# Sample attention in two groups of four, key products on VectorE from PSUM, low parts on GpSimd, and gate units and value rounds among the heads

## The chip, the cores and the metric

One core of one Trainium2 chip runs the whole program in one launch. The core has five instruction streams that matter here: TensorE (PE, with its weight loads shown as PEld), VectorE (DVE), ScalarE (ACT), GpSimd (POOL) and SyncE (SP), the queue from which most transfers are issued. The metric is the device time of one execution in microseconds (us). Within a profile, times are counted from the start of the span.

## What is computed

A two-layer decoder step for 256 prompt rows and 8 sample rows, which share all weights. The change touches layer 0 only. Cut to that layer:

```python
z = rmsnorm(x, norm_g) @ w_in                       # 1024 -> 3584 columns: qa ka va qb kb vb gb, 512 each
qa, ka, va, qb, kb, vb, gb = split(z)
qa, ka, qb, kb = rope(qa), rope(ka), rope(qb), rope(kb) * 64 ** -0.5
# mixer A: prompt rows attend causally among themselves;
# each sample attends its 1024 cached keys (8 pages of 128, by a page table) and its own key:
gate = einsum('bhd,bnhd->bhn', qa, mean of the keys of each block of 256)   # 4 blocks
sel = the 3 blocks with the largest gate
oa = softmax over the selected blocks and the own key (qa . k / 8) @ values
# mixer B: retention, 8 heads, with a state s0 per sample: o = (q k^T * decay) v + q s ; s_new = g s0 + k^T v
ob = head_rmsnorm(ob, ret_g) * silu(gb)
x = x + concat(oa, ob) @ w_out
```

After it come a gated ConvFFN, layer 1 (an mLSTM) and a second ConvFFN.

## The kernel before

**Orders.** Every engine has one program, written out by hand: `@block.sync` (L306), `@block.gpsimd` (L460), `@block.scalar` (L610), `@block.vector` (L1045) and `@block.tensor` (L1551). An engine runs its rows in that order and waits on semaphores; no scheduler moves anything. What stands behind a waiting row waits too.

**The input projection.** `z` is kept turned (columns on partitions) as 28 tiles `z0[:, u]` of 128 columns and 264 rows, one "unit" each. `unit` (L1569 to L1571) is 24 matmuls: each weight tile is split into a high part `w_hi` (ACT, L629) and a low part `w_lo` (DVE, L1061), and a unit adds high by high, high by low and low by high in one PSUM bank. Weights come in pairs of units ("raws", 1 MB) into a ring of four; SP's `load_raw` (L318) waits until the low parts of the raw it overwrites are made. `w_lo` is made three units ahead (LOOK). Units 0 to 7 and 12 to 19 are roped: ACT evacuates them (L687), PE swaps halves (L1640), POOL multiplies by cosines (L509), DVE multiplies the swapped bank by sines (L1108) and adds (L1111). The others ("straight") are evacuated by DVE, times `rstd` (L1124). A table of jobs lets PE turn tiles back into rows (L1612, L1614) and broadcast the eight sample queries to all partitions (L1602, evicted to SBUF by ACT, L682) after given units.

**Cached keys.** 32 pairs of key pages (0.5 MB each) come into a ring of four `kv` buffers (SP, L332). POOL multiplies each pair by the broadcast query in SBUF (L498), DVE sums over the 64 channels of a head (L1116) into `sc_all`. From unit 10 a pair goes to each unit, and the rest is spread over the heads. Before each group of four pairs SP reads page numbers into registers.

**The heads.** After unit 27 a loop over 8 heads does the prompt's attention and retention. Per head PE makes scores (`attn_s` L1649), turns the probabilities (L1656), multiplies by values (L1662 to L1664) and does the retention's scores (L1680); DVE masks and takes maxima (L1144 to L1148), ACT exponentiates, scales and evicts (L715 to L733).

**After the heads.** All 64 rows (8 samples by 8 heads) of the sample's scores are turned (PE L1713), DVE chooses blocks (L1196 to L1212), ACT exponentiates (L783), DVE normalizes (L1223 to L1226), PE turns them back (L1760, L1764) and ACT evicts `pts` (L787). Then come the own values (L1789) and eight `v_round`s (L1784), each 16 matmuls over four samples and two pages of values, with the retention state's updates (L1733, whose operand POOL makes, L521), the sample's retention outputs (L1743) and the squares for the head norm (L1752) between them. Then DVE and ACT do the head norm (L1241, L1074 to L1076, L1246, L1250), DVE makes three low parts of the output weights (L1061) and picks the diagonal (L1258), PE gathers it (L1805) and the output projection begins.

**Queues of transfers.** SP issues weights, key pages and value pages. POOL's queue loads the retention state `s0` (1 MB) near the program's start; ACT's queue stores the new one.

Of the kernel before, what the change touches and what calls it, by code (L numbers as in the profile page):

```python
# [21 lines left out]
P = 128  # L22
# [3 lines left out]
NB = 8  # L26
# [38 lines left out]
JOBS_AFTER = {5: [("t", "qa", 2)], 6: [("b", 0)], 7: [("b", 1)], 8: [("b", 2)], 9: [("b", 3)],  # L65
# [7 lines left out]
STRAIGHT = [u for u in range(28) if u not in ROPED]  # L73
# [41 lines left out]
def build(nc, consts, x_prompt, x_sample, cache_k, cache_v, page_table, state_ret, state_mlstm_C, state_mlstm_n,  # L115
# [4 lines left out]
    with ExitStack() as ctx:  # L120
# [22 lines left out]
        x = sbuf(ctx, "x", [P, KT, T])  # L143
        sq = sbuf(ctx, "sq", [P, KT, T])
# [7 lines left out]
        convb = [sbuf(ctx, f"convb{l}", [P, NB, 2, FT]) for l in range(2)]  # L152
        rstd = sbuf(ctx, "rstd", [P, T])
# [5 lines left out]
        with ExitStack() as st:  # L159
# [3 lines left out]
            kv = [sbuf(st, f"kv{i}", [P, 2, 512]) for i in range(4)]  # L163
            smx = [sbuf(st, f"smx{i}", [P, 384]) for i in range(2)]
            ptt = [sbuf(st, f"ptt{i}", [P, 384]) for i in range(2)]
            rmk = [sbuf(st, f"rmk{i}", [P, 384]) for i in range(2)]
            sc_all = sbuf(st, "sc_all", [P, NPAGE, NB, H])
            s0 = sbuf(st, "s0", [P, 4, NB, DA])
# [11 lines left out]
        qb = [sqf[:, 512 * i:512 * i + 512] for i in range(4)]  # L180
        prow = sqf[0:64, 0:PAST]
# [15 lines left out]
        with ExitStack() as st:  # L197
# [5 lines left out]
            pick3 = sbuf(st, "pick3", [64, 8], F32R)  # L203
# [12 lines left out]
        def as_pair(two_pages):  # L216
# [4 lines left out]
        v_home = [raw_pairs[0:4], raw_pairs[4:8], kv, w_pairs[0:4], w_pairs[4:8],  # L221
                  act_pairs + [tok["ka"], as_pair(zf[:, 20 * T:20 * T + 1024])], kv, raw_pairs[4:8]]

        def v_landed(n, s):

            if n in (2, 6):
                return sem(f"kv_landed{s}"), 32 * (9 + n // 6)
            if n in (0, 1, 7):
                return sem("v_raw_landed"), 384 if n == 7 else 256
            return sem("v_far_landed"), 384 if n == 5 else 256  # L230
# [28 lines left out]
        def evacuated(u):  # L259

            if u in ROPED:
                return sem("roped_raw"), ROPED.index(u) + 1
            return sem("evac_done"), STRAIGHT.index(u) + 1

# [12 lines left out]
        y_bank = {(0, 0): 4, (0, 1): (E_DN1 + 4) % RING, (1, 0): 5, (1, 1): 6, (2, 0): (E_DN1 + 5) % RING, (2, 1): (E_DN1 + 6) % RING}  # L277

# [33 lines left out]
        def _(sp):  # L312
# [9 lines left out]
            def page_pair(j, cache, freed):  # L322
# [5 lines left out]
                if freed is not None:  # L328
                    sp.wait_ge(*freed)
                for t in range(2):  # L330
                    row = pages[0][2 * (j % 4) + t]
                    sp.dma_start(kv[j % 4][:, t, :], cache[0, bass.ds(row, 1)].rearrange("o p h d -> p (o h d)")  # L332
                                 ).then_inc(sem(f"kv_landed{j % 4}"), 16)

            def k_pages(j):

                page_pair(j, cache_k, (sem("k_reduced"), j - 3) if j >= 4 else None)
# [3 lines left out]
            def v_pair(n, s, *freed):  # L341
# [8 lines left out]
                for t in range(2):  # L350
                    row = picked[0][2 * s + t]
                    sp.dma_start(v_home[n][s][:, t, :], cache_v[0, bass.ds(row, 1)].rearrange("o p h d -> p (o h d)")  # L352
                                 ).then_inc(v_landed(n, s)[0], 16)

            for half in range(2):
                sp.dma_start(x_tok[:, :, 512 * half:512 * half + 512],
                             x_prompt[0].rearrange("(t p) n -> p t n", p=P)[:, :, 512 * half:512 * half + 512]
                             ).then_inc(sem(f"x_landed{half}"), 16)
            for n in range(14):
                load_raw(n, w_in0[:, :, 256 * n:256 * n + 256])  # L360
                if n == 4:
                    sp.wait_ge(sem("pages_landed"), 16)
                    for j in range(4):
                        k_pages(j)
                if n >= 10:
                    k_pages(2 * n - 16)
                    k_pages(2 * n - 15)
            for i in range(20):
                k_pages(12 + i)

                if i < 8:
                    v_pair(i // 4, i % 4, ("lo_ready", 22 + 2 * (i // 2)))
                elif i < 16:
                    v_pair(3 + (i - 8) // 4, i % 4, ("mm_done", 25 + (i - 8) // 2))
            v_pair(5, 0, ("mm_done", 28))
            v_pair(5, 1)
            v_pair(5, 2, ("stored", 64))
            v_pair(5, 3, ("jobs_out", len(JOBS)))
            for s in range(4):
                v_pair(2, s, ("k_reduced", 29 + s))  # L380
# [4 lines left out]

            out0_raw(0, 2)
            out0_raw(1, 4)
            for s in range(4):
                v_pair(7, s, ("v_used", 5 + s))
            for s in range(4):  # L390
                v_pair(6, s, ("v_used", 9 + s))
            out0_raw(2, 30)
            out0_raw(3, 32)
# [47 lines left out]
            sp.wait_ge(sem("q_b"), 2 * NB)  # L441
# [20 lines left out]
        def _(pool):  # L462
# [12 lines left out]
            for b in range(NB):  # L475
                pool.dma_start(s0[:, :, b, :], state_ret[0, b].rearrange("(c q) d e -> (q d) c e", q=2)
                               ).then_inc(sem("s0_landed"), 16)

# [13 lines left out]
            def k_mult(j):  # L492

                b = j // 4
                if j % 4 == 0:
                    pool.wait_ge(sem("jobs_out"), JOBS.index(("b", b)) + 1)
                pool.wait_ge(sem(f"kv_landed{j % 4}"), 32 * (j // 4 + 1))
                G.tensor_tensor(kv[j % 4][:], kv[j % 4][:], qb[b % 4].unsqueeze(1).to_broadcast([P, 2, 512]),  # L498
                                ALU.mult).then_inc(sem("k_mult"), 1)

            for u in range(28):
                if u in ROPED:
                    r = ROPED.index(u)
                    pool.wait_ge(*evacuated(u))
                    if r == 0:
                        pool.wait_ge(sem("dve_step"), 5)
                    if r >= 2:
                        pool.wait_ge(sem("roped"), r - 1)
                    G.tensor_tensor(rmk[r % 2][:, 0:T], z0[:, u, :], cos, ALU.mult).then_inc(sem("cos_prod"), 1)  # L509
                if u >= 8:  # L510
                    k_mult(u - 8)
            for j in range(20, 32):
                k_mult(j)


            pool.wait_ge(sem("k_mult"), 32)
            pool.wait_ge(sem("jobs_out"), len(JOBS))
            for h in range(H):
# [9 lines left out]
            G.tensor_tensor(z0[:, 24:28, :], z0[:, 24:28, :], z0[:, 8:12, :], ALU.mult).then_inc(sem("ob_gated"), 1)  # L528
# [1560 lines left out]
```

## Time and profile before

| what | us |
|---|---|
| runs | 894.96, 900.22, 899.88 (median 899.88) |
| profiled execution, device time | 895.82 |
| its span | 894.0 |
| input projection, first unit to end of unit 23 | 19.3 to 126.3 |
| units 24 to 27 and the way into the heads | 126.3 to 149.6 |
| heads (first turn of probabilities to last product) | 149.6 to 201.1 |
| sample softmax and first state updates | 201.1 to 216.3 |
| value rounds to the squares | 216.3 to 252.5 |
| head norm to the output projection | 252.5 to 272.5 |
| output projection to the end | 272.5 to 894.0 |

The profile is of one execution. A row of the windows gives, for one stretch, the busy time of each engine, the mean granted TensorE clock as a share of the full one, and what the transfers moved. A row of the timeline gives start, duration, engine, line, operation and tiles, and in brackets how long the engine sat idle before it and what released it. A line's own view gives the least, median and greatest duration of its instructions.

### The profile page before, as it was taken

The numbers are of one execution on the slowest core, as the hardware profiler recorded it, in microseconds if no ns is written. First come the engines' busy times: TensorE is split into PE (matmuls) and PEld (weight loads), VectorE is DVE, ScalarE is ACT, GpSimd is POOL, SyncE is SP. The second block draws the span as 40 slices with busy tenths as digits, with TensorE's granted clock in tenths as the row PEclk, the third lists the DMA queues.
The fourth block names the chain that finished last, engine by engine and source line by source line (L and its number), as shares of the span: only waits on it lengthen the run. The fifth ranks groups of instructions, "written<-read, shape, count | busy, mean of one in ns | idle before, by whom it ended". The sixth has DMA issues, their size and how long they took to land.

```text
span 894.0 us, 16943 instructions
## 1 busy us (share of the span) xinstructions
PE 822.7 (92%) x6158; PEld 745.5 (83%) x6158; DVE 607.4 (68%) x924; ACT 425.4 (48%) x714; POOL 260.0 (29%) x230
## 2 busy tenths in 40 slices
PE   4899985896959999999999999979979999999997
PEld 3888884572419999999999999967679999999996
DVE  3578987555064798888556656759876988887453
ACT  3534332333043655555445533576455655555443
POOL 6145974651011232222100000172223322222010
PEclk9999997556677999999999999999989999999997
DMA  9946667870944465553566666525536655544531
GB/s 277 319 132 194 218 209 274 312 252 22 294 140 134 158 217 182 173 176 118 170 192 180 187 186 188 140 73 154 169 104 204 220 186 174 174 152 136 184 130 49
DMA packets 153925, 159.83 MB, mean 179 GB/s; under 512 B 10800, under 2 KB 135356, under 8 KB 153854
## 3 DMA queue, kind: packets, MB, share of 16 engines
q1 hardware_dynamic: 145568, 153.21, 53.3%
q10 hardware_dynamic: 7438, 4.21, 1.7%
q0 software_dynamic: 864, 1.68, 0.7%
q8 instruction: 34, 0.56, 0.3%
q14 instruction: 21, 0.17, 0.1%
HBM read 150.76 MB, written 8.50 MB: 178 GB/s over the span
## 4 chain that ended last, share of the span: by engine, by line
PE 76%; DVE 9%; SPq 4%; ACT 3%; DMA 3%; issue 3%; POOL 1%; ACTq 0%; DVEq 0%; POOLq 0%
PE bank L1569 21%; PE bank L1570 21%; PE bank L1571 21%; DVE w_lo L1061 2%; PE bank L1784 2%; DMA w_raw<-in_ab_w_in 2%; SPq L352 1%; DVE sc_all L1116 1%; SPq L332 1%; ACT w_hi L629 1%; PE bank L1743 1%; DMA kv<-in_cache_k 1%; PE bank L1916 1%; POOL kv L498 1%; SPq L346 1%
## 5 line engine op out<-in xcount | busy, mean ns | idle before, releaser
L1061 DVE TENSOR_TENSOR w_lo<-w_raw,w_hi 128x1024 fp32r<-128x1024 f32 (+2 forms) x230 | 295.6, 1288 | 94.0 <-ACT w_hi L629 93.7
L629 ACT ACTIVATE w_hi<-w_raw 128x1024 fp32r<-128x1024 f32 (+2 forms) x230 | 227.5, 992 | 250.2 <-PE bank L1571 237.0
L1569 PE MATMUL bank<-actB_hi,w_hi 128*128 128x264 f32 x704 | 200.4, 285 | 1.4 <-DVE actB_lo L1067 1.4
L1570 PE MATMUL bank<-actB_lo,w_hi 128*128 128x264 f32 x704 | 199.5, 283 | 0.0
L1571 PE MATMUL bank<-actB_hi,w_lo 128*128 128x264 f32 x704 | 199.3, 283 | 0.0
L1569 PE MATMUL bank<-actA_hi,w_hi 128*128 128x264 f32 x624 | 185.1, 297 | 8.3 <-DVE w_lo L1061 5.4
L1570 PE MATMUL bank<-actA_lo,w_hi 128*128 128x264 f32 x624 | 180.4, 289 | 0.0
L1571 PE MATMUL bank<-actA_hi,w_lo 128*128 128x264 f32 x624 | 180.0, 288 | 0.0
L1569 PEld LDWEIGHTS bank<-actA_hi,w_hi 128*128 128x128 f32 x624 | 121.2, 194 | 16.1 <-issue 12.4
L1569 PEld LDWEIGHTS bank<-actB_hi,w_hi 128*128 128x128 f32 x704 | 132.6, 188 | 1.8 <-DVE actB_lo L1067 1.6
L1570 PEld LDWEIGHTS bank<-actB_lo,w_hi 128*128 128x128 f32 x704 | 132.7, 188 | 0.1
L1571 PEld LDWEIGHTS bank<-actB_hi,w_lo 128*128 128x128 f32 x704 | 132.0, 187 | 0.0
L1570 PEld LDWEIGHTS bank<-actA_lo,w_hi 128*128 128x128 f32 x624 | 121.3, 194 | 0.3
L1571 PEld LDWEIGHTS bank<-actA_hi,w_lo 128*128 128x128 f32 x624 | 120.6, 193 | 0.0
L1570 PE MATMUL bank<-hff_lo,w_hi 128*128 128x264 f32 x352 | 100.1, 284 | 0.0
L1569 PE MATMUL bank<-hff_hi,w_hi 128*128 128x264 f32 x352 | 100.0, 284 | 0.0
L1571 PE MATMUL bank<-hff_hi,w_lo 128*128 128x264 f32 x352 | 100.0, 284 | 0.0
L547 POOL TENSOR_TENSOR ffg<-ffg,fft 128x264 f32<-128x264 f32 x44 | 56.7, 1288 | 113.0 <-ACT fft L840 109.9
L498 POOL TENSOR_TENSOR kv<-kv,sq 128x1024 f32<-128x1024 f32 x32 | 81.1, 2541 | 27.0 <-DMA kv<-in_cache_k 27.0
L490 POOL TENSOR_TENSOR sq<-sq 128x264 f32<-128x264 f32 x27 | 27.1, 1004 | 185.3 <-ACT sq L638 184.6
L1571 PEld LDWEIGHTS bank<-hff_hi,w_lo 128*128 128x128 f32 x352 | 66.4, 189 | 0.0
L1569 PEld LDWEIGHTS bank<-hff_hi,w_hi 128*128 128x128 f32 x352 | 66.1, 188 | 0.0
(353 smaller groups left out, 1114.9 us busy)
## 6 DMA issues: line engine op xcount, KB each, us to landing
w_raw<-in_ffn_w SPq DMA_DIRECT2D x44, 1024.0 KB, 5.1
kv<-in_cache_k SPq DMA_DIRECT2D x64, 256.0 KB, 3.8
w_raw<-in_c_w_in SPq DMA_DIRECT2D x16, 1024.0 KB, 5.7
w_raw<-in_ab_w_in SPq DMA_DIRECT2D x14, 1024.0 KB, 6.3
w_raw<-in_ffn_w SPq DMA_DIRECT2D x16, 768.0 KB, 4.4
w_raw<-in_ffn_w SPq DMA_DIRECT2D x16, 640.0 KB, 4.1
w_raw<-in_cache_v SPq DMA_DIRECT2D x24, 256.0 KB, 4.6
v_far<-in_cache_v SPq DMA_DIRECT2D x16, 256.0 KB, 5.0
```

Of the source, the lines that this page charges most:

```text
L332: sp.dma_start(kv[j % 4][:, t, :], cache[0, bass.ds(row, 1)].rearrange("o p h d -> p (o h d)")).then_inc(sem(f"kv_landed{j % 4}"), 16)
L346: picked[0] = nc.values_load_multi_w_load_instructions(rows, engines=[mybir.EngineType.SP], min_val=0, max_val=NPOOL - 1)[1]
L352: sp.dma_start(v_home[n][s][:, t, :], cache_v[0, bass.ds(row, 1)].rearrange("o p h d -> p (o h d)")).then_inc(v_landed(n, s)[0], 16)
L490: G.tensor_tensor(sq[:, 0, :], sq[:, 0, :], sq[:, k, :], ALU.add).then_inc(sem("sq_added"), 1)
L498: G.tensor_tensor(kv[j % 4][:], kv[j % 4][:], qb[b % 4].unsqueeze(1).to_broadcast([P, 2, 512]), ALU.mult).then_inc(sem("k_mult"), 1)
L547: G.tensor_tensor(ffg[s][:], ffg[s][:], fft[s][:], ALU.mult).then_inc(sem("gated"), 1)
L629: A(whi[u % RING][:, 0:nk, :], raw[pair_of(u) % RING][:, 0:nk, first_col(u):first_col(u) + P], ACT.Copy).then_inc(sem("hi_ready"), 1)
L1061: V.tensor_tensor(wlo[u % RING][:, 0:nk, :], raw[pair_of(u) % RING][:, 0:nk, first_col(u):first_col(u) + P], whi[u % RING][:, 0:nk, :].bit ...
L1569: M(bank[b][:, 0:T], hi[:, k, :], src[0][:, k0 + k, :], start=first and k == 0, stop=False)
L1570: M(bank[b][:, 0:T], hi[:, k, :], src[1][:, k0 + k, :], start=False, stop=False)
L1571: ins = M(bank[b][:, 0:T], lo[:, k, :], src[0][:, k0 + k, :], start=False, stop=last and k == nk - 1)
L1784: ins = M(v_out(g, s), pts[:, page, 8 * b:8 * b + 8], v_home[n][s][:, t, :], start=False, stop=page == NPAGE - 1)
```

## The change

- **Key products.** `k_step(j)` on DVE multiplies a pair of key pages by the query and sums the pair before it. The query is no longer copied to SBUF: PE broadcasts it by one fp32r matmul (high and low parts of the query stacked in `q2`) into a PSUM bank that DVE reads. The ring `kv` has six buffers instead of four, two of them lying where `s0` goes later. Steps 0 to 21 stand among units 7 to 23 by a table (`K_FROM`), the rest two to a head.
- **GpSimd** makes the low parts of units 3 to 27, multiplies by the cosines and does the rope's addition. Later it multiplies the gates by `rstd`.
- **ACT** evacuates all 28 units. Turned `va` and `vb` get `rstd` as a per-partition scale. One bank, not two, takes the swapped halves.
- **Units 24 to 27** (the gates) move from before the heads to among heads 0 to 2.
- **Sample softmax in two groups** of four samples (32 rows). Group 0 is turned behind units 22 and 23, chosen by DVE in head 0, exponentiated in head 1, normalized in head 2, turned back in head 4; its own values and value rounds 0 to 3 stand in heads 5 to 8. Group 1 is turned in heads 6 and 7 and chosen behind the last head's norm.
- **Transfers.** `s0` is loaded by SP once all key pairs are reduced; the new state is stored by SP. Value pages have other buffers.
- **Tail.** Two of the low parts of the output weights stand ahead of the diagonal, the third behind it.

```diff
+QUERY_AFTER = {6: 0, 9: 1, 12: 2, 16: 3, 20: 4, 21: 5}
+QUERY_BANK = (3, 7, 3, 7, 3, 7, 4, 7)
+KRING = 6
+K_FROM = [0] * 8 + [1, 2, 3, 5, 6, 7, 9, 10, 11, 12, 13, 14, 15, 16, 19, 21, 22]
+K_LOADED = {4: 6, 10: 7, 11: 9, 12: 12, 13: 15}
+U_LATE = 24
...
             for n in range(14):
                 load_raw(n, w_in0[:, :, 256 * n:256 * n + 256])
...
-                if n >= 10:
-                    k_pages(2 * n - 16)
-                    k_pages(2 * n - 15)
...
+                for j in range(loaded, K_LOADED.get(n, loaded)):
+                    k_pages(j)
+                loaded = K_LOADED.get(n, loaded)
+            for r, upto in enumerate((20, 23, 26, 29)):
...
+                for j in range(loaded, upto):
+                    k_pages(j)
+                loaded = upto
+                for s in range(2 * (r % 2), 2 * (r % 2) + 2):
+                    v_pair(r // 2, s, ("lo_ready", 22 + 2 * r))
...
+            def split_lo(u):
...
+                G.tensor_tensor(wlo[u % RING][:], raw[u // 2 % RING][:, :, first_col(u):first_col(u) + P],
+                                whi[u % RING][:].bitcast(F32), ALU.subtract).then_inc(sem("lo_ready"), 1)
...
             for u in range(28):
+                if u + LOOK < 28:
+                    split_lo(u + LOOK)
...
+                if u - 1 in ROPED:
+                    rope_add(u - 1)
                 if u in ROPED:
...
+                    rope_cos(u)
...
+            def k_step(j):
+
+                if j < KPAIRS:
+                    b = j // 4
+                    dve.wait_ge(sem("q_b"), b + 1)
+                    dve.wait_ge(sem(f"kv_landed{j % KRING}"), 32 * (j // KRING + 1))
+                    V.tensor_tensor(kv[j % KRING][:], kv[j % KRING][:], bank[QUERY_BANK[b]][:, :].unsqueeze(1).to_broadcast([P, 2, 512]),
+                                    ALU.mult).then_inc(sem("k_mult"), 1)
+                if j:
+                    dve.wait_ge(sem("k_mult"), j)
+                    V.tensor_reduce(sc_all[:, 2 * ((j - 1) % 4):2 * ((j - 1) % 4) + 2, (j - 1) // 4, :],
+                                    kv[(j - 1) % KRING][:].rearrange("p t (h d) -> p t h d", h=H), AX, ALU.add).then_inc(sem("k_reduced"), 1)
...
-            for n in range(LOOK):
+            dve.wait_ge(sem("lo_ready"), U_OUT0)
+            for n in range(2):
                 split_lo(U_OUT0 + n)
```

The rows below are the programs' own, in order. DVE, in the input projection: before, a low part of the weights (L1061) stands in every unit, with the sum of a key pair (L1116) behind the rope's two rows or the evacuation.

```order
L1116 TENSOR_REDUCE sc_all<-kv2 128x2x8
L1061 TENSOR_TENSOR w_lo0<-w_raw0,w_hi0 128x1024
L1108 TENSOR_TENSOR smx0<-bank4,cst 128x264
L1111 TENSOR_TENSOR z0<-smx0,rmk0 128x264
L1116 TENSOR_REDUCE sc_all<-kv3 128x2x8
L1061 TENSOR_TENSOR w_lo1<-w_raw0,w_hi1 128x1024
L1108 TENSOR_TENSOR smx1<-bank5,cst 128x264
```

The changed program, DVE at units 12 to 14 (`kv` is the ring of key pairs, `bank7` and `bank3` hold a query, `bank4` the swapped halves):

```order
L1184 TENSOR_TENSOR dgs<-cst,sm 8x64
L1172 TENSOR_TENSOR kv0<-kv0,bank7 128x1024
L1176 TENSOR_REDUCE sc_all<-kv5 128x2x8
L1164 TENSOR_TENSOR smx0<-bank4,cst 128x264
L1172 TENSOR_TENSOR kv1<-kv1,bank7 128x1024
L1176 TENSOR_REDUCE sc_all<-kv0 128x2x8
L1172 TENSOR_TENSOR kv2<-kv2,bank3 128x1024
L1176 TENSOR_REDUCE sc_all<-kv1 128x2x8
```

The low parts and the rope's addition are gone from DVE, and the sine product (L1164) of a roped unit stands behind a key product that waits for its pages. GpSimd at units 12 to 14, after the change (before, a unit here was a cosine product L509 and a key product L498):

```order
L505 TENSOR_TENSOR w_lo3<-w_raw3,w_hi3 128x1024
L516 TENSOR_TENSOR rmk0<-z0,cst 128x264
L505 TENSOR_TENSOR w_lo0<-w_raw0,w_hi0 128x1024
L523 TENSOR_TENSOR z0<-smx0,rmk0 128x264
L516 TENSOR_TENSOR rmk1<-z0,cst 128x264
L505 TENSOR_TENSOR w_lo1<-w_raw0,w_hi1 128x1024
```

A unit now holds a low part of the weights, an addition and a cosine product. PE behind the last head's products, before (L1713 to L1764 are the turns of the softmax, L1723 and L1733 the retention state, L1789 the own values, L1784 a value round):

```order
L1713 MATMUL bank4<-cst,sc_all 64x128 x4
L1713 MATMUL bank5<-cst,sc_all 64x128 x4
L1717 MATMUL bank7<-ones,dgs 64x1
L1723 MATMUL bank3<-tok_vb,z0 64x64 x16
L1733 MATMUL bank0<-sq,tks_kb 64x512 x2
L1733 MATMUL bank1<-sq,tks_kb 64x512 x2
L1760 MATMUL bank7<-cst,sm 8x64
L1764 MATMUL bank6<-cst,sq 128x64 x8
L1789 MATMUL bank6<-tks_va,dgp 8x512 x4
L1789 MATMUL bank7<-tks_va,dgp 8x512 x4
L1784 MATMUL bank6<-w_raw2,pts 8x512 x2
```

PE inside head 5, after the change (L1799 turns probabilities, L1792 makes scores, L1805 multiplies by values, L1823 is the retention's score, L1733 the own values and L1743 a value round):

```order
L1799 MATMUL bank6<-cst,smx0 128x128 x3
L1792 MATMUL bank2<-z0 128x128
L1793 MATMUL bank2<-z0 128x256
L1805 MATMUL bank0<-ptt1,tok_va 64x128
L1823 MATMUL bank5<-z0 128x256
L1824 MATMUL bank5<-z0 128x128
L1733 MATMUL bank7<-tks_va,dgp 8x512 x4
L1743 MATMUL bank7<-w_raw2,pts 8x512 x2
L1743 MATMUL bank7<-w_raw3,pts 8x512 x2
```

The own values and the first value round of group 0 stand between the retention's scores of one head and its products for an earlier one.

## Rows read from the trace of the kernel before

**Rows 1.** The page: its span, and the chain that ended last, by engine
```profile
span 894.0 us, 16943 instructions
...
PE 76%; DVE 9%; SPq 4%; ACT 3%; DMA 3%; issue 3%; POOL 1%; ACTq 0%; DVEq 0%; POOLq 0%
```
**Rows 2.** Windows: stretch, busy us of each engine, granted clock, transfers' share, GB/s
```profile
0.00:19.30 19.30, 6.83 (x25) 3.92 (x26) 6.05 (x14) 5.50 (x9) 14.41 (x28) 1.00 0.95 270
19.30:126.30 107.00, 100.80 (x692) 89.51 (x693) 86.83 (x89) 47.99 (x77) 58.85 (x31) 0.98 0.67 224
126.30:149.60 23.30, 14.64 (x121) 13.71 (x119) 18.21 (x23) 5.99 (x16) 11.86 (x6) 0.88 0.70 251
149.60:201.10 51.50, 45.81 (x173) 32.90 (x174) 27.42 (x50) 19.42 (x61) 30.09 (x14) 0.52 0.79 269
201.10:216.30 15.20, 7.71 (x61) 4.50 (x60) 11.64 (x26) 4.98 (x15) 4.10 (x4) 0.76 0.10 32
216.30:252.50 36.20, 34.90 (x251) 13.59 (x252) 1.87 (x4) 4.65 (x4) 4.46 (x3) 0.68 0.65 204
252.50:272.50 20.00, 8.51 (x56) 5.13 (x54) 13.45 (x22) 7.73 (x11) 0.00 (x0) 0.69 0.49 157
```
**Rows 3.** Windows of a few us, among the heads and among the value rounds
```profile
180.00:190.00 10.00, 10.00 (x35) 7.21 (x35) 7.62 (x15) 4.20 (x15) 9.65 (x5) 0.50 0.66 216
...
222.00:226.00 4.00, 2.75 (x14) 0.38 (x6) 0.75 (x1) 0.00 (x0) 1.79 (x2) 0.92 0.42 128
```
**Rows 4.** Lines: line, operation, shapes, count | busy us, mean ns | idle: PE's query broadcasts
```profile
L1602 PE MATMUL bank<-tks_qa,cst 8*128 8x512 f32 x16 | 9.0, 639 | 0.0
```
**Rows 5.** Timeline: a row of POOL and one of DVE at units 18 and 19
```profile
106.85 2.55 POOL L498 TENSOR_TENSOR kv<-kv,sq 128x1024 f32<-128x1024 f32 x1
```
```profile
108.23 2.24 DVE L1061 TENSOR_TENSOR w_lo<-w_raw,w_hi 128x1024 fp32r<-128x1024 f32 x1
```
**Rows 6.** Single lines: duration in ns (least/median/greatest), first and last start
```profile
L498 POOL TENSOR_TENSOR kv<-kv,sq x32: 2337/2378/3388, 59.7 to 187.2; 128x1024 f32<-128x1024 f32 x32
```
```profile
L509 POOL TENSOR_TENSOR rmk<-z,cst x16: 746/762/1749, 32.4 to 109.4; 128x264 f32<-128x264 f32 x16
```
```profile
L1116 DVE TENSOR_REDUCE sc_all<-kv x32: 1197/1208/1221, 72.9 to 190.5; 128x16 f32<-128x1024 f32 x32
```
```profile
L1469 DVE TENSOR_TENSOR prod<-cs,bank x16: 677/680/682, 605.0 to 644.4; 128x512 f32<-128x512 f32 x16
```
**Rows 7.** Transfers on SP: times issued, KB each, median us from issue to landing
```profile
kv<-in_cache_k SPq DMA_DIRECT2D x64, 256.0 KB, 3.8
...
w_raw<-in_ab_w_in SPq DMA_DIRECT2D x14, 1024.0 KB, 6.3
```
**Rows 8.** Timeline of SP between a value pair and the next key pair
```profile
140.94 1.81 SPq L352 DMA_DIRECT2D w_raw<-in_cache_v  x2
145.54 0.85 SPq L332 DMA_DIRECT2D kv<-in_cache_k  x2
150.74 0.86 SPq L352 DMA_DIRECT2D v_far<-in_cache_v  x2
```
**Rows 9.** Timeline of DVE: a head's mask, and the choice of blocks (first, one slow, last)
```profile
146.59 0.54 DVE L1144 TENSOR_TENSOR smx<-bank,cst 128x384 f32<-128x384 f32 x1
```
```profile
202.89 1.21 DVE L1196 TENSOR_REDUCE sm<-sq 64x4 f32<-64x1024 f32 x1 [0.40 <-ACT sq L771]
...
205.85 1.01 DVE L1204 TENSOR_SCALAR sm<-sm 64x2 f32<-64x2 f32 x1
...
210.55 0.22 DVE L1212 TENSOR_SCALAR sm<-sm 64x4 f32<-64x4 f32 x1
```
**Rows 10.** Windows for single lines: the value rounds L1784 alone
```profile
216.30:252.50 36.20, 17.98 (x96) 2.77 (x96) 0.68 0.65 204
```
**Rows 11.** Timeline of DVE ahead of the output projection
```profile
263.59 3.49 DVE L1061 TENSOR_TENSOR w_lo<-w_raw,w_hi 128x1024 fp32r<-128x1024 f32 x3
```
**Rows 12.** Line L1713, PE's turn of the sample's scores
```profile
L1713 PE MATMUL bank<-cst,sc_all x8: 272/273/298, 201.1 to 201.9; 128*64 128x128 f32 x8
```

More of the change, by code:

```diff
@@ L163, in build @@
             kv = [sbuf(st, f"kv{i}", [P, 2, 512]) for i in range(4)]
+            with ExitStack() as su:
+                head_pairs = [sbuf(su, f"v_head{i}", [P, 2, 512]) for i in range(2)]
             smx = [sbuf(st, f"smx{i}", [P, 384]) for i in range(2)]
@@ L689, in _, with evac @@
+            def evac(u):
+                act.wait_ge(sem("mm_done"), u + 1)
+                A(z0[:, u, :], bank[in0_bank(u)][:, 0:T], ACT.Copy, scale=DA ** -0.5 if u < 4 or 16 <= u < 20 else 1.0
+                  ).then_inc(sem("evac"), 1)
+            for u in range(U_LATE):
+                evac(u)
                 if u + LOOK + 1 < U_OUT0:
@@ L1139, in attn_max @@
+            dve.wait_ge(sem("roped"), 16)
             def attn_max(h):
@@ L1615, in job, with query @@
                 ins.then_inc(sem("jobs_in"), 1)
-            for u in range(28):
-                claim(u % RING, evacuated(u)[0].name, evacuated(u)[1])
-                unit(u, u % RING, actA, ready=("norm_lo", 0) if u == 0 else None)
+            def query(b):
+                claim(QUERY_BANK[b], "k_mult", 4 * b + 4)
+                if b == 0:
+                    pe.wait_ge(sem("rows_lo"), 1)
+                    pe.wait_ge(sem("param_out"), 7)
+                M(bank[QUERY_BANK[b]][:, :], pick3[:, b:b + 1].to_broadcast([64, P]), q2[:], start=True, stop=True).then_inc(sem("q_b"), 1)
@@ new lines, in samp_turn @@
+            def samp_turn(g):
+                claim(4, "own_diag", g + 3)
+                pe.wait_ge(sem("samp_p"), 2 * g + 1)
+                M(bank[4][0:NB, 0:32], sm[0:32, 39:40].to_broadcast([32, NB]), ident[0:32, 0:32], start=True, stop=True
+                  ).then_inc(sem("own_s"), 1)
+                claim(4, "samp_pt_out", g + 1)
+                pe.wait_ge(sem("samp_p"), 2 * g + 2)
+                for page in range(NPAGE):
+                    ins = TR(bank[4][:, 256 + 32 * page:288 + 32 * page], prow[g][:, P * page:P * page + P], ident[0:32, 0:32])
+                ins.then_inc(sem("samp_pt"), 1)
@@ new lines, in v_out, with v_own, v_round @@
+            def v_out(g, s):
+                return bank[7 - g][32 * s:32 * s + H, :]
+            def v_own(g):
+                claim(7 - g, "samp_own", g + 1)
+                pe.wait_ge(sem("own_diag"), g + 3)
+                for s in range(4):
+                    M(v_out(g, s), dgp[:, 4 * g + s, :], tks["va"][:], start=True, stop=False)
+            def v_round(n):
+                g, i = n // 4, n % 4
+                pe.wait_ge(sem("samp_pt_out"), g + 1)
+                pe.wait_ge(sem(f"v_landed{n}"), 128)
+                for t in range(2):
+                    for s in range(4):
+                        b, page = 4 * g + s, 2 * i + t
+                        ins = M(v_out(g, s), pts[:, page, 8 * b:8 * b + 8], v_home[n][s][:, t, :], start=False, stop=page == NPAGE - 1)
+                        if t:
+                            ins.then_inc(sem("v_used"), 1)
@@ L1620, in _, with in0_unit @@
+            def in0_unit(u):
+                claim(in0_bank(u), "evac", u + 1)
+                unit(u, in0_bank(u), actA, ready=("norm_lo", 0) if u == 0 else None)
+            for u in range(U_LATE):
+                in0_unit(u)
                 if u == 0:
@@ L1788, in _ @@
[L1788 to L1800 removed]
+            samp_turn(1)
@@ L1801, in _ @@
+            for h in range(4, 8):
+                state_update(h)
+            v_own(1)
+            v_round(4)
+            for q in range(2):
+                for c in range(4):
+                    ret_o(q, c)
+            v_round(5)
+            for c in range(4):
+                ret_squares(c)
+            v_round(6)
+            v_round(7)
             claim(5, "mix_lo", 5)
```

603 lines of the change are left out of this document (316 added, 287 removed), and 4 rows, old and new, of the table JOBS_AFTER.

## Prediction

> **What bounds the kernel now.** The page's chain of waits comes first: PE ends last for 76% of the span, DVE for 9% [rows 1]. So I ask where PE is slow or idle, and go to windows by stage [rows 2]. From 19.3 to 126.3 us PE is busy for 100.80 of 107.00 us at a clock of 0.98: the projection is PE's. From 149.6 to 201.1 it is busy for 45.81 of 51.50, but at a clock of 0.52, so the heads are PE's too, at the lower of the two levels (1.2 of 2.4 GHz). From 201.1 to 216.3 it works for 7.71 of 15.20: it waits for the sample's softmax. From 216.3 to 252.5 it is busy for 34.90 of 36.20 at 0.68, and from 252.5 to 272.5 for 8.51 of 20.00. Short windows show that the clock there is a mix of both levels: 0.50 from 180 to 190 although PE never stops, 0.92 from 222 to 226 with PE busy for 2.75 of 4.00 [rows 3]. All behind 272.5 us is the same program in both kernels, so the change is worth what it moves the output projection's start, 272.5.
>
> **Input projection.** The state's load leaves the first stretch: 1 MB at that stretch's 270 GB/s is 3.9 us at most, 0 if the first weights were ahead of it [rows 2]; I take 1.0, so the first unit starts at 18.3. PE's work to the end of unit 23 is 100.8 us; the eight query broadcasts in it cost 9.0 [rows 4], 1.1 each, and six of half the passes cost 3.3; group 0's turns come to 0.5, half of the eight that run for 1.1 us from 201.1 [rows 12]. That makes 95.6, and with the idle 6.2 us of before unit 23 would end at 18.3 + 95.6 + 6.2 = 120.1.
>
> POOL's new load: 25 low parts at 2.38 us, the price of its key products of the same size, and 32 cosine products and additions at 0.76 [rows 6], so 59.5 + 24.3 = 83.8 us in a stretch of about 105. It is covered by being three units ahead. Rows show what the move costs in engine time: DVE makes three low parts in 3.49 us, 1.16 each [rows 11], POOL needs twice that. The Trainium skill says the same as a rule against this change (GPSIMD Engine Reference, section 4.1, Engine selection: elementwise work belongs on VectorE, GpSimd is about half as fast). If the rule priced the path, 25 x 1.22 = 30.5 us would be lost; by the rows the stretch has 20 us to spare and the term is nothing.
>
> The key pages are late instead. Pairs 6 to 14 go out behind raws 10 to 13, and a raw goes out when a low part three units ahead of PE is made. From the raw's issue to the pages' landing I count 6.3 + 3.8 = 10.1 us [rows 7], 2.7 units of some 3.8 us. Raw 10 goes at about unit 10, and its pair is asked for at unit 12; raw 12 at unit 14, with pair 9 asked for in unit 14: up to 2.7 units late. DVE runs in order, so a sine product stands behind the waiting key product, and PE's next swap waits for that product since there is one bank for it. PE asks for it one unit later, so 1.7 units, 6.5 us, is the most, and 0 the least (before, no pages stood ahead of the sines). I take 5.0: unit 23 ends at 125.1 instead of 126.3.
>
> **Into the heads.** DVE's last step of this stage waits for pairs 20 and 21. Pair 19 goes when pair 14 is summed, in unit 20, at about 114. Behind it SP reads page numbers for values (150.74 - 146.39 = 4.35 us) and issues two pairs (1.81), then reads numbers for keys (145.54 - 142.75 = 2.8) and issues two pairs (1.7) [rows 8]: 124.7, landed at 128.5. A step is a product and a sum. The product reads PSUM; no row of that size exists. Two halves of 128x512 from PSUM cost 2 x 0.68 = 1.36, the sum of as many elements 1.21 [rows 6]; I take 1.25, a step 2.45. Two steps end at 133.4. Then the mask and maxima of head 0 (1.2), the choice for group 0, two more steps (4.9) and, as before from 146.59 [rows 9] to the first turn at 149.6, 3.0 us. The choice took 202.89 to 210.77, 7.9 us, of which four small rows like the 1.01 at 205.85 [rows 9] ran beside POOL's state products at 1.0 instead of 0.2; POOL is idle in head 0, so 4.7. The first turn comes at 133.4 + 1.2 + 4.7 + 4.9 + 3.0 = 147.2, where it was 149.6. Gate unit 24 lies under this wait.
>
> **Heads.** PE's old work here is 45.81 x 0.52 = 23.8 us at the full clock, and 24.6 with one head's scores more [rows 2]. New in it: three gate units, 3.0 us each before (14.64 us from 126.3 to 149.6 less 2.6 for turns and first scores, over four [rows 2]); four value rounds at 17.98 / 8 = 2.25 [rows 10]; half the own values, as half a round, 1.1; the turns and two broadcasts, 2.0. What the clock will be is the open term. The old heads ran at 0.52, the stretch with value rounds at 0.68. With units and rounds strewn in I take 0.60 for the old work, 24.6 / 0.60 = 41.0, gate units between 3.0 and 6.0, 4.5 each, and the rounds at their mean. Of the 5.7 us idle half is filled by the new work. So 41.0 + 13.5 + 9.0 + 1.1 + 2.0 + 2.9 = 69.5, and the heads end at 216.7, 15.6 later than before.
>
> **After the heads.** Before, 15.2 + 36.2 = 51.4 us to the squares [rows 2]. Gone are the 7.5 us in which PE waited for the softmax (group 1's choice, exponentials and norm lie beside the last products and the state's updates), four rounds (9.0), half the own values (1.1) and half the turns (1.1): 32.7. If the covering PE work is short, group 1's choice of 4.7 us comes back. The head norm keeps its 20.0 less one low part (1.16, it moves behind the diagonal): 18.9. State load and stores are behind other transfers, with the DMA share at 0.79 or less [rows 2]; the state is asked for only after the heads, so I price it at 0, up to 3 if it queues behind value pages.
>
> **Sum.** 147.2 + 69.5 + 32.7 + 18.9 = 268.3, against 272.5: 4.2 us earlier. Against the profiled execution's 895.8 (span 894.0 and 1.8 around it) that is 891.6; against the median of 899.88, which stands 4.1 higher since two of three runs were near 900, 895.7. I put the forecast halfway, 893.5.
>
> **Rivals.**
> 1. *The clock rises in the heads.* For it: rows at 0.92 among value rounds [rows 3]. Against it: 0.50 with PE fully busy in the same rows. Old work at 0.80 is 30.8 (10.2 less), units 3.0 (4.5 less), rounds at 1.53 (2.9 less): 17.6 us, 876.
> 2. *It stays at the lower level; the other side.* The heads were at 0.50 for long stretches without PE stopping [rows 3]. Old work at 0.52 is 47.3 (6.3 more), units 6.0 (4.5 more), rounds 2.25 x 0.68 / 0.50 = 3.06 (3.2 more): 14.0 us, 907.5. It decides from a clock of about 0.56 down: what was moved out of the tail was then cheaper there.
> 3. *POOL becomes the projection's bound.* While DVE makes low parts, both engines slow each other: POOL's key product takes 2.55 and DVE's low part 2.24, not 1.16 [rows 5, 11]; POOL's cosines reach 1.75 [rows 6]. At 25 x 2.55 + 32 x 1.75 = 119.8 POOL misses 107 by 12: 905.5. Against it: DVE's sums, which read one tile, never leave 1.197 to 1.221 us beside POOL [rows 6], and the key product reads only one tile from SBUF. The Trainium skill (SBUF — State Buffer, Who interferes with whom) has it as a rule: a DVE instruction with at most one SBUF input does not contend with GpSimd. By that rule the term is 0; the rows agree for sums, and show no product of this form beside POOL.
> 4. *The key pages are in time.* Then 5.0 us less: 888.5.
>
> **Chances.** Forecast 0.42 (its own range 885 to 902), rival 1 0.23, rival 2 0.18, rival 3 0.09, rival 4 0.08. The range reaches from just below rival 1 to just above rival 2: 875 to 910. About 1% is what a measurement of this kernel tells from no change. Faster by more: all of rival 1, half of rival 4, a quarter of the forecast's case, 0.38. Slower by more: rival 2 for the most part (0.12), half of rival 3, an eighth of the forecast's case, 0.22. Between: 0.40.
>
> **What the profile of the changed kernel would show.** Right: DVE's key product at 1.2 to 1.4 us; POOL's low parts at 2.4; PE waiting in units 13 to 19 for a sine product whose engine waits for key pages; the first turn near 147, the heads' end near 217, at most a few us of PE idle behind them, the output projection near 268. Wrong: a clock in the heads at 0.5 or above 0.75, unit 23 ending before 121 or after 130, PE waiting for group 1's choice, or for the state. What would upset the sum most is the clock, since one tenth of it is worth some 7 us.

## The result and the profile after

The changed kernel takes 916.66 us (median of 4 runs, 914.5 to 919.48), the kernel before 898.26 beside it (894.96 to 900.22): a ratio of 1.0235, 95% interval 1.0198 to 1.0272. (Ratios here and below compare the fast runs as the record does; the two medians alone give 1.0205.) The forecast was 893.5 us, 875 to 910. It was wrong in size and in sign.

The windows of the changed kernel, cut at the same events as [rows 2] (end of unit 23, first turn of probabilities, last product of the heads, squares, output projection):

```profile
18.40:136.30 117.90, 101.61 (x691) 93.69 (x691) 64.71 (x72) 46.75 (x80) 79.35 (x57) 0.93 0.61 204
136.30:156.60 20.30, 8.39 (x54) 6.54 (x54) 17.56 (x34) 7.27 (x19) 2.88 (x2) 0.73 0.88 303
156.60:235.70 79.10, 65.34 (x339) 41.49 (x339) 35.57 (x74) 26.11 (x85) 4.42 (x3) 0.75 0.58 185
235.70:273.00 37.30, 33.19 (x230) 19.05 (x230) 5.86 (x14) 6.09 (x7) 8.53 (x7) 0.63 0.62 201
273.00:292.00 19.00, 8.65 (x56) 5.28 (x54) 12.24 (x20) 6.20 (x10) 0.00 (x0) 0.74 0.42 111
```

The columns are those of [rows 2]: PE, PEld, DVE, ACT, POOL, granted clock, transfers' share, GB/s. The reader is to see two things. PE's idle time (the stretch less PE's busy time) has grown in the first three stretches, to 16.3, 11.9 and 13.8 us from 6.2, 8.7 and 5.7. And TensorE's clock in the heads, on which the prediction laid most weight, is 0.75 and not 0.52: it rose, and the kernel was slower all the same.

| event (us from the start of the span) | before | after | predicted |
|---|---|---|---|
| unit 7 evacuated | 58.6 | 67.7 | |
| unit 23 ends | 126.3 | 136.3 | 125.1 |
| first turn of probabilities | 149.6 | 156.6 | 147.2 |
| last product of the heads | 201.1 | 235.7 | 216.7 |
| squares | 252.5 | 273.0 | 249.4 |
| output projection | 272.5 | 291.9 | 268.3 |

Unit by unit the evacuations tell where the projection lost its 10 us: units 1 to 4 come within 0.1 us of before, units 5 and 6 0.9 later, and unit 7 9.1 later. Behind it the lateness shrinks to 5.2 at unit 9 and grows to 9.3 at unit 17, to end at 10.0. So there is one jump, and then a second, slower loss.

**The jump.** The timeline around unit 7, PE, then DVE, then POOL:

```profile
61.55 0.76 PE L1693 MATMUL bank<-q,pick 64*128 64x512 f32 x1 [6.27 <-issue]
```
```profile
55.78 5.67 DVE L1231 TENSOR_TENSOR q<-tks_qa,q 8x512 fp32r<-8x512 f32 x1
```
```profile
54.88 2.33 POOL L505 TENSOR_TENSOR w_lo<-w_raw,w_hi 128x1024 fp32r<-128x1024 f32 x1
57.18 0.73 POOL L523 TENSOR_TENSOR z<-smx,rmk 128x264 f32<-128x264 f32 x1
57.88 0.73 POOL L516 TENSOR_TENSOR rmk<-z,cst 128x264 f32<-128x264 f32 x1
58.58 2.33 POOL L505 TENSOR_TENSOR w_lo<-w_raw,w_hi 128x1024 fp32r<-128x1024 f32 x1
```

PE waits 6.27 us ahead of the first query broadcast (L1693). In the program that waits for the queries' low part (the bracket names no releaser), a DVE row of 8x512 (L1231) that takes 5.67 us. POOL's rows run without a gap until 60.91; the DVE row ends at 61.45, 0.54 later. From 61.5 to 65.5 PE then works at a granted clock of 0.50.

**The second loss.** Waits from 60 to 136 us, of DVE and of POOL (for what, us in total, times, longest):

```profile
DVE kv L1172 <- DMA kv<-in_cache_k: 11.2, 4, 5.2
```
```profile
POOL z L523 <- DVE smx L1164: 17.7, 5, 7.7
POOL w_lo L505 <- ACT w_hi L653: 6.8, 4, 3.0
```

DVE waits for key pages with a sine product behind them, POOL's addition waits for that product, and POOL's low parts stand behind the addition. Against the kernel before, units 7 to 23 take only 0.9 us longer (68.6 against 67.7). What the late pages take is what this stretch would have gained, as the second experiment shows.

### The profile page after: what moved, and what is told of

It reads as the page before. It is cut to its first block, busy times and chain, and to the rows that moved or that the text cites. A ratio compares the mean times of both kernels' runs of the same rounds, so it can differ in the third digit from the quotient of the medians.

```text
span 914.7 us, 17040 instructions
## 1 busy us (share of the span) xinstructions
PE 828.8 (91%) x6176; PEld 752.6 (82%) x6176; DVE 585.1 (64%) x926; ACT 428.3 (47%) x732; POOL 238.5 (26%) x233
## 4 chain that ended last, share of the span: by engine, by line
PE 77%; DVE 7%; issue 6%; ACT 4%; DMA 3%; POOL 2%; SPq 0%; ACTq 0%; DVEq 0%; POOLq 0%
PE bank L1644 21%; PE bank L1645 20%; PE bank L1646 20%; PE bank L1743 2%; DMA w_raw<-in_ab_w_in 2%; PE bank L1860 1%; DVE w_lo L1116 1%; PE bank L1850 1%; POOL w_lo L505 1%; PE bank L2040 1%; ACT w_hi L653 1%; PE bank L1823 1%; PE bank L1805 1%; PE bank L2087 1%; POOL z L523 1%
## 5 line engine op out<-in xcount | busy, mean ns | idle before, releaser
L1116 DVE TENSOR_TENSOR w_lo<-w_raw,w_hi 128x1024 fp32r<-128x1024 f32 (+2 forms) x205 | 246.1, 1203 | 89.9 <-ACT w_hi L653 89.6
L1645 PE MATMUL bank<-actB_lo,w_hi 128*128 128x264 f32 x704 | 199.5, 283 | 0.0
L1644 PE MATMUL bank<-actA_hi,w_hi 128*128 128x264 f32 x624 | 189.7, 304 | 7.4 <-DVE w_lo L1116 4.6
L1645 PE MATMUL bank<-actA_lo,w_hi 128*128 128x264 f32 x624 | 183.8, 295 | 0.0
L1646 PE MATMUL bank<-actA_hi,w_lo 128*128 128x264 f32 x624 | 183.3, 294 | 0.0
L1644 PEld LDWEIGHTS bank<-actA_hi,w_hi 128*128 128x128 f32 x624 | 125.1, 200 | 12.4 <-issue 8.5
L1645 PEld LDWEIGHTS bank<-actA_lo,w_hi 128*128 128x128 f32 x624 | 125.2, 201 | 0.4
L1646 PEld LDWEIGHTS bank<-actA_hi,w_lo 128*128 128x128 f32 x624 | 124.1, 199 | 0.0
L498 POOL TENSOR_TENSOR sq<-sq 128x264 f32<-128x264 f32 x27 | 27.1, 1003 | 182.6 <-ACT sq L662 181.8
L1645 PEld LDWEIGHTS bank<-hff_lo,w_hi 128*128 128x128 f32 x352 | 66.2, 188 | 0.0
```

What stands on the lines that cost most here:

```text
L498: G.tensor_tensor(sq[:, 0, :], sq[:, 0, :], sq[:, k, :], ALU.add).then_inc(sem("sq_added"), 1)
L1116: V.tensor_tensor(wlo[u % RING][:, 0:nk, :], raw[pair_of(u) % RING][:, 0:nk, first_col(u):first_col(u) + P], whi[u % RING][:, 0:nk, :].bit ...
L1644: M(bank[b][:, 0:T], hi[:, k, :], src[0][:, k0 + k, :], start=first and k == 0, stop=False)
L1645: M(bank[b][:, 0:T], hi[:, k, :], src[1][:, k0 + k, :], start=False, stop=False)
L1646: ins = M(bank[b][:, 0:T], lo[:, k, :], src[0][:, k0 + k, :], start=False, stop=last and k == nk - 1)
```

## The experiments

Twelve kernels ran. Ratios are to the kernel before, run beside them; the changed kernel's is 1.0235. All but the last four start from the changed kernel and carry one or more edits. Times of events are from one profiled execution each; starts differ by up to 3 us from one to the next (unit 7 comes at 56.8 and 60.0 in two kernels that are alike up to there), so spans between events are the safer reading. "The gather" is the end of PE's gather ahead of the output projection (291.4 in the changed kernel).

### The queries' low part

```diff
-                    V.tensor_tensor(q2[32:32 + NB, :], tks["qa"][:], q2[0:NB, :].bitcast(F32), ALU.subtract).then_inc(sem("rows_lo"), 1)
+                    V.tensor_tensor(q2[32:32 + NB, :], bank[5][0:NB, :], q2[0:NB, :].bitcast(F32), ALU.subtract).then_inc(sem("rows_lo"), 1)
```

> The changed kernel with one edit: the low part of the sample queries (DVE L1231, 8x512) reads the query from its PSUM bank instead of from SBUF, so the row has one SBUF input instead of two. In the changed kernel the row took 5.67 us while GpSimd ran four SBUF rows without a gap, PE then waited 6.3 us, and unit 7 was evacuated 9.1 us later than before. Theory A (the row was held off by GpSimd's rows): it falls to 0.5 to 0.8 us, unit 7 comes at most 2 us later than before (60.6 or earlier), unit 23 moves 5 to 9 us earlier (127 to 131 instead of 136.3), and the whole kernel gains 5 to 9 us. Rival B (the row is slow in itself, or PE waited for a weight or a bank): the row stays above 2 us, or PE waits as long for something else, and the time moves by less than 2 us.

Measured: 913.36 us, ratio 1.0221 (1.0174 to 1.0268). The row, least, median and greatest:

```profile
L1231 DVE TENSOR_TENSOR q<-bank,q x1: 680/680/680, 54.6 to 54.6; 8x512 fp32r<-8x512 f32 x1
```

From 5.67 to 0.68 us with one operand in PSUM; in the six profiled kernels that kept both operands in SBUF the row took 5.62 to 5.68. From unit 6 to unit 7 it is 5.3 us instead of 12.8, so the row had cost 7.5. Unit 7 comes at 59.0, unit 23 at 129.3, the first turn at 147.5 (9.1 earlier). So theory A holds for the row and for the projection, and fails for the whole: the last product is 6.3 us earlier, the gather ahead of the output projection 4.0, and the ratio can't be told from the changed kernel's. The heads, 81.9 us here against 79.1, ran at a clock of 0.72 against 0.75, and the stretch behind them at 0.57 against 0.63.

### The key pages

```diff
-K_LOADED = {4: 6, 10: 7, 11: 9, 12: 12, 13: 15}
+K_LOADED = {4: 6, 9: 7, 10: 9, 11: 12, 12: 15, 13: 18}
```

> The changed kernel with one edit: the key pairs stand one raw earlier in SP's order (pair 6 behind raw 9, 7 and 8 behind 10, 9 to 11 behind 11, 12 to 14 behind 12, 15 to 17 behind 13). In the changed kernel DVE waited 14.5 us in five places for key pages, and with it the sine products, GpSimd's additions (21.4 us waiting for them) and the next swaps. Theory A (lateness of the pages costs the projection): DVE's waits for pages fall under 6 us, unit 23 comes 2 to 5 us earlier, the kernel gains 2 to 5 us. Rival B (the weights behind the pages come late instead, or the wait is covered): unit 23 moves by less than 1.5 us and the kernel by less than 2 us.

Measured: 905.45 us, ratio 1.0118 (1.0071 to 1.0166). The same waits as above, of DVE and of POOL, from 60 to 136 us:

```profile
DVE kv L1172 <- DMA kv<-in_cache_k: 1.6, 1, 1.6
```
```profile
POOL z L523 <- DVE smx L1164: 9.8, 3, 7.6
```

Theory A, and more than it said. From unit 7 to unit 23 the kernel takes 61.6 us (67.2 to 128.8), the changed one 68.6, the one with the first edit 70.3. 61.6 over 16 units is 3.85 each, and it is 61.6 or 61.7 again in all five later kernels that have this edit and low parts on POOL. Nearly all of the gain reaches the end: the last product comes 9.8 earlier, the gather 8.4.

### Group 1's choice

On DVE, `samp_choose(1)` behind the last two `ret_weights` instead of ahead of them.

> The changed kernel with one edit: on DVE the choice of blocks for group 1 stands behind the last two masks of the retention's scores instead of ahead of them. In the changed kernel PE was busy for 1.49 of 5 us from 225 to 230, when DVE chose. Theory A (PE's last products wait for masks that stand behind the choice): that gap goes, the last product comes 3 to 5 us earlier, the kernel gains 2 to 4 us. Rival B (PE only waits later, at the turn of group 1's probabilities, which come as much later): the time moves by less than 1.5 us.

Measured: 918.27 us, ratio 1.0255 (1.0206 to 1.0305). No gain; rival B, as far as the intervals tell. The gap moved: PE now waits 6.1 us in one place for the decayed keys (DVE L1289), which stand behind the choice on DVE, where the changed kernel waits 1.6 us.

### Key steps in the early heads

```diff
-                for j in range(22 + 2 * h, min(24 + 2 * h, KPAIRS + 1)):
+                for j in range(20 + 2 * h if h else 22, min(22 + 2 * h, KPAIRS + 1)):
```

> The changed kernel with one edit: key steps 22 to 32 stand one head later on DVE, so that between the choice for group 0 and the norm of head 0 there are no key steps (4.7 us in the changed kernel). Theory A (DVE's early heads hold PE): the first turn of probabilities comes 4 to 5 us earlier (about 152 instead of 156.6), and the kernel gains 3 to 5 us. Rival B (the same steps then hold the next heads and group 1's turns): the first turn comes earlier, but the last product does not by more than 1.5 us.

Measured: 913.0 us, ratio 1.0225 (1.0176 to 1.0274). The first turn comes 6.9 us earlier (149.7), the last product 5.4 and the gather 4.0. That is theory A in the trace; in the time the step is within the intervals. The keys' last sum goes from 195.7 to 199.5.

### Gate units ahead of the heads

PE: `in0_unit(25)`, `(26)` and `(27)` directly behind unit 24's jobs, ACT's evacuations likewise.

```diff
                 job(n)
+            in0_unit(25)
+            in0_unit(26)
+            in0_unit(27)
             query(6)
```

> The changed kernel with one part undone: gate units 25, 26 and 27 stand ahead of the first turn of probabilities again (behind unit 24) instead of among heads 0 to 2. In the changed kernel PE was busy for 8.4 of the 20.3 us from the end of unit 23 to the first turn, and the three units cost 24.4 us of summed busy time in the heads (8.5 + 8.0 + 7.9, overlapping), some 13 us by the clock. Theory A (the units' place costs time: ahead of the heads they lie under a wait): the first turn stays within 2 us of 156.6, the last product comes 8 to 12 us earlier (224 to 228), the kernel gains 7 to 12 us. Rival B (the heads are held by VectorE and ScalarE, or the units keep TensorE's clock up): the last product moves by less than 4 us.

Measured: 906.64 us, ratio 1.0088 (1.0053 to 1.0124). With the key pages it is one of the two large effects; their intervals overlap. Windows from unit 23 to the first turn, and on to the last product:

```profile
136.30:157.40 21.10, 17.08 (x126) 15.41 (x126) 16.40 (x34) 8.61 (x22) 4.50 (x3) 0.92 0.89 312
157.40:226.00 68.60, 56.30 (x267) 32.83 (x267) 35.53 (x74) 25.24 (x82) 2.81 (x3) 0.65 0.61 197
```

Against the changed kernel's windows, PE's busy time ahead of the first turn doubles, from 8.39 to 17.08 us, and that turn comes only 0.8 later. The heads shrink from 79.10 to 68.60. Theory A: the units had left a wait that covered them for a place where nothing does. The clock in the heads is lower (0.65 against 0.75), so with the units it was higher, and that was worth less than their place.

### Value rounds behind the heads

`v_own(0)` and rounds 0 to 3 moved behind the first four state updates.

> The changed kernel with one part undone: the own values and value rounds 0 to 3 of group 0 stand behind the heads, after the first four state updates, instead of among heads 5 to 8; the rest stays. They took 12.0 + 1.9 us of PE's time in the heads. Theory A (PE is the limit in both places, so it is the same work at the same price): the heads end 12 to 15 us earlier, the tail is as much longer, and the kernel moves by less than 3 us. Rival B (among the heads they fill time in which PE would wait): the heads end less than 9 us earlier and the kernel loses 4 to 9 us. Rival C (they disturb the heads, and group 1's choice is better hidden under them): the kernel gains 4 us or more.

Measured: 921.92 us, ratio 1.0279 (1.0238 to 1.0319), 0.44% above the changed kernel's; the intervals overlap. The heads take 73.5 us instead of 79.1, so 5.6 less and not 12 to 15, and from the last product to the gather 67.8 instead of 55.7. In the trace that is rival B: among the heads more than half of the 13.9 us of the rounds and own values lies in waits. So this part of the change does what it is there for, though the time alone doesn't show it.

### The edits together

> The changed kernel with two edits together: the query's low part from PSUM, and the key pairs one raw earlier in SP's order. Alone, the first moved the first turn of probabilities by 9.1 us and the time by 3.3, the second the first turn by 9.3 us and the time by 11.2. Theory A (two separate losses in the projection): the first turn comes near 140, and the time gains 13 to 16 us. Rival B (one hides the other, since either is taken up by the wait for the last key pairs): the first turn stays at 145 to 147, and the time gains 9 to 12 us.

The first two edits: 904.6 us, ratio 1.0074 (1.0039 to 1.011). The first turn comes at 136.6, 20.0 earlier, where 9.1 and 9.3 had been measured alone. Some of that is the start: unit 1 comes at 33.5 in this execution and at 36.9 in the changed kernel's. Counted from unit 1, the first turn comes 16.6 us earlier, and 8.0 and 9.0 for the edits alone, so theory A holds in the trace. In the time the gain is 1.6%, some 14 us, but against the key pages' edit alone (1.0118) the intervals overlap. The profiled execution, 896.86 us, was the fastest of seven.

> The changed kernel with three edits: the query's low part from PSUM, the key pairs one raw earlier, and gate units 25 to 27 ahead of the heads. Theory A (the three losses are separate): 916.7 - 13 - 9 = 893 to 897 us, level with the kernel before. Rival B (what is gained in the projection is lost in the heads again): 900 to 908 us.

With the gate units as well: 893.71 us, ratio 0.9959 (0.9929 to 0.9989), so well below the changed kernel and level with the kernel before or 0.4% faster: theory A. The ratios alone fell by 0.14, 1.17 and 1.47 points from 1.0235, 2.78 in sum; together they fall by 2.76. With intervals of 0.3 to 0.5 points to either side, the losses are shown to add up, but an agreement that close is luck. The stretches from unit 23 to the first turn, the heads, and up to the squares:

```profile
121.60:142.60 21.00, 17.03 (x125) 15.54 (x126) 17.46 (x34) 8.44 (x22) 4.42 (x3) 0.92 0.94 322
142.60:211.40 68.80, 56.48 (x267) 32.97 (x267) 35.58 (x74) 25.29 (x82) 2.85 (x3) 0.65 0.63 201
211.40:247.50 36.10, 32.02 (x231) 17.66 (x231) 6.30 (x15) 6.09 (x7) 8.53 (x7) 0.67 0.62 205
```

Unit 23 ends at 121.6 and the heads at 211.4, 10 us later than before with more work in them; from there to the gather it is 54.2 us, where the kernel before took 70.9.

### On top of the three edits

Four kernels start from this one. Low parts of units 3 to 27 on DVE again:

> The kernel with all three edits, and the low parts of units 3 to 27 back on VectorE (GpSimd keeps the rope's cosines and additions). VectorE then has per unit a low part of 1.2 us (or 2.2, if it meets GpSimd's rows), a key step of 2.4 and a sine product of 0.43. Theory A (the low parts on GpSimd are worth their move): the projection becomes VectorE's, units 7 to 23 take 66 to 76 us instead of 61.6, and the kernel loses 4 to 12 us. Rival B (VectorE has room, and GpSimd's price of twice as much was no gain): units 7 to 23 within 2 us of 61.6, and the time within 2 us.

Measured: 903.0 us, ratio 1.0091 (1.0053 to 1.0129), so 1.3% slower than with the low parts on GpSimd. Theory A in the time, but in another place than it said: units 7 to 23 take 64.3 us, which neither theory gave. From unit 23 to the first turn it is 26.3 instead of 21.0, with DVE busy for 23.12. One unit of that kernel's DVE, start, duration, line and operation:

```profile
103.02 0.41 DVE L1159 TENSOR_TENSOR smx<-bank,cst 128x264 f32<-128x264 f32 x1
103.36 1.20 DVE L1167 TENSOR_TENSOR kv<-kv,bank 128x1024 f32<-128x1024 f32 x1
104.49 1.20 DVE L1171 TENSOR_REDUCE sc_all<-kv 128x16 f32<-128x1024 f32 x1
105.62 1.20 DVE L1111 TENSOR_TENSOR w_lo<-w_raw,w_hi 128x1024 fp32r<-128x1024 f32 x1
```

The period is 3.73 us and DVE has no gap in it, while POOL waits 2.27 us per unit for the sine product. With the key products on VectorE, moving the low parts to the slower engine paid.

The three others change little. Round 5 ahead of the retention outputs, or between their halves:

> The kernel with all three edits, and value round 5 moved ahead of the sample's retention outputs, so that two rounds of 16 large matmuls stand ahead of the 128 small ones. In the changed kernel the outputs took 13.3 us at a clock of 0.50, in the one with three edits 11.0, in the kernel before 9.3 (rounds stood ahead of each half). Theory A (the outputs run at whatever clock the rounds ahead of them left): they fall to 7 to 9.5 us, and the kernel gains 1.5 to 4 us on the one with three edits. Rival B (the clock falls at a place that this order doesn't reach): they stay at 10.5 to 13.5 us and the time moves by less than 1.5 us.

> The kernel with all three edits, and value round 5 moved between the two halves of the sample's retention outputs, as a round stood before. Theory A (as above): the first half stays at some 5.5 us, the second falls to 4.2 to 5.0, and the kernel gains 0.5 to 1.5 us. Rival B: no change of more than 0.5 us in the outputs.

Measured: 896.44 us, ratio 0.9982 (0.9955 to 1.0009), and 898.2 us, 1.0013 (0.9977 to 1.0049). The 128 small matmuls took 11.6 us in both, 11.04 without the move: no gain, nearest to rival B in both. And the key steps one head later:

> The kernel with all three edits, and key steps 22 to 32 one head later on VectorE. On the changed kernel alone this moved the first turn of probabilities by 6.9 us and the time by some 3.7. With the gate units ahead of the heads PE waits only 1.7 us for the first turn. Theory A (the two edits fill the same gap): the first turn moves by less than 3 us and the time by less than 2 us. Rival B (the early heads are still VectorE's): the last product comes 4 us earlier and the kernel gains 3 us or more.

Measured: 895.52 us, ratio 0.9974 (0.9946 to 1.0002), the first turn at 142.7 against 142.6: theory A, the two edits filled the same gap. The same 128 matmuls took 13.41 us here, at a clock of 0.50, though the edit is not near them. Of the thirteen traces of the changed kernel and its variants nine have 13.41 us, and four have 10.9 to 11.6, with only the first half of the 128 faster.

## Why the prediction was wrong, by its own steps

The output projection starts at 291.9, 23.6 us later than forecast. By stage that is 11.2 up to unit 23, 1.8 less into the heads, 9.6 in the heads, 4.6 behind them, and 0.1.

**Unit 23 at 125.1 (136.3 measured).** Two terms failed. The six query broadcasts were priced as PE's passes alone, 3.3 us, and the low part ahead of the first as nothing. That DVE row cost 7.5 us at unit 7. That rows with two SBUF tiles can meet GpSimd's stood in the text, under rival 3, but it was held only against the key products and POOL's own rows, which it left alone, as measured (least/median/greatest in ns):

```profile
L505 POOL TENSOR_TENSOR w_lo<-w_raw,w_hi x25: 2328/2386/2419, 25.4 to 137.8; 128x1024 fp32r<-128x1024 f32 x25
```
```profile
L1172 DVE TENSOR_TENSOR kv<-kv,bank x32: 1198/1209/1222, 68.5 to 187.6; 128x1024 f32<-128x1024 f32 x32
```

The list of DVE's remaining rows with two SBUF tiles was not gone through. The second term is the key pages: 5.0 us, at most 6.5. The edit that takes it away gives 7.0 (68.6 to 61.6), and 8.7 where the jump is gone too. Here only the sine product was counted as late, but POOL's addition waits for it, and low parts, raws and the next key pages stand behind that. This reading is from the waits and the programs' orders; no run takes the loop apart. Some 1.7 of the 11.2 us is in neither term.

**Into the heads, 22.1 us (20.3).** Right in size: the key product 1.21 us (1.25 taken), and the choice for group 0 from 144.40 to 149.07, 4.7 us, as said. But "Gate unit 24 lies under this wait" should have led on: the wait was long enough for all four, as the windows of the gate units' experiment show.

**Heads, 69.5 us (79.1).** PE's busy time was 65.3, against 66.6 in the sum, but its parts missed in both directions. By PE's rows the old work took some 37 us (41.0 in the sum, at a clock of 0.60 where 0.75 was measured) and the gate units 12 (13.5). The rounds took 12 (9.0), the own values, turns and broadcasts 5 (3.1). So the total is right in part by luck. What failed is the idle time, 13.8 us and not 2.9: "Of the 5.7 us idle half is filled by the new work". The longest waits of PE and of ACT in the heads:

```profile
PE bank L1799 <- ACT ptt L785: 9.5, 6, 2.8
```
```profile
ACT z L734 <- PE bank L1646: 16.6, 3, 6.1
```

PE waits for ACT's eviction of turned probabilities (L785). On ACT that stands behind rows that the change put there and that wait for PE's new work: 16.6 us for the gate units' banks (L734), 10.2 for group 1's scores and 6.7 for group 0's turned probabilities. At the end PE waits 2.7 us for a mask behind group 1's choice, a wait that the prediction had named as a sign of being wrong. So the new work brought waits of its own instead of filling old ones. That is read from waits and orders; no run isolates it. With gate units 25 to 27 ahead of the heads PE is still idle for 12.3 us there, and ACT then waits 9.7 us for DVE's maxima, which stand behind key steps. The gate units' cost was in the sum, so moving them showed a cheaper place (the heads are 10.5 us shorter) and not the missing term.

**After the heads, 32.7 us (37.3).** The rounds, the own values and the wait left the tail as said. Most of the difference is the retention outputs, taken over at 9.3 us and measured at 13.4, at the lower clock (0.50). What decides their clock stays open: placing value rounds ahead of or between them did not lower them. **Head norm, 18.9 (19.0):** right.

**Rivals.** None was the case. Rival 2 had the right side and the nearest time (907.5) for the wrong reason, since the clock rose. Rival 1 had the clock's rise and the wrong sign. What rival 3 feared for POOL's rows befell one DVE row that it did not name. Unit 23 after 130, one of the prediction's own signs of being wrong, came true.

Still open is why 9.1 us at the first turn became 4.0 at the end in the first experiment. The windows show a lower clock in both stretches behind. The kernel with the first two edits has the same heads; there they took 78.5 us at 0.78 instead of 81.9 at 0.72, and all but 0.8 us of the gain reached the output projection. So the loss doesn't belong to the edit, but what sets the clock no run separates.

## What to carry to other kernels

When rows move to GpSimd until it has no gaps, go through every VectorE row with two SBUF tiles, the small ones first, and ask who waits for it: one such row ahead of TensorE cost 7.5 us where the move had been priced at nothing, and an operand in PSUM took the row from 5.67 to 0.68 us. When in-order engines are chained, price a late transfer round the whole loop (product, addition, weights, next transfer) and not at the first wait. Before large work is strewn among small, look whether it lay under a wait where it was: the same three units cost 0.8 us in one place and 10.5 in the other.

## What the runs showed of the hardware

A VectorE row of 8x512 with both tiles in SBUF took 5.62 to 5.68 us in six kernels while GpSimd ran on without a gap until some 0.5 us before the row's end, and 0.68 with one tile in PSUM beside the same rows of GpSimd, or 0.67 for L1182, of the same size in SBUF, while GpSimd was idle. The Trainium skill (SBUF — State Buffer, Who interferes with whom) says that a VectorE instruction with two SBUF inputs contends with a GpSimd instruction that reads SBUF, and that the shared ports are an exclusive lock. The trace agrees that one side waited and the other did not (GpSimd's rows took 2.33 and 0.73 us, no longer than elsewhere), and goes further: the row was not let in at the boundaries between GpSimd's rows at 57.2, 57.9 and 58.6 us either. In the kernel before, a low part on VectorE beside gapless GpSimd rows did get in at a boundary, and the GpSimd row behind it, at 109.36, took 1.74 us instead of 0.76 [rows 5, 6]. What makes the two differ no run shows.
